# The first transfers of a transformer-layer kernel in another order

## What was changed

For the first sequence, SyncE issues x tiles 0 to 2, the identity and BCM as before. It then waits for block 0 to be scaled before it issues tile 3 and the first constants, waits for the latent weights to land before the remaining constants and tile 4, and waits for the u columns of group 0 before tiles 5 to 7. For both sequences GpSimd loads the 128 u columns of group 0 by themselves in one transfer with a semaphore of its own, right behind the latent columns; the other 384 u columns follow in two halves. The matmuls of group 0 wait for the new semaphore, those of group 1 for the old one.

```diff
+    WU0 = sig("w_u0_in", 16)
...
                     load_bc_mix(s)
-                    for n in range(2, 5):
-                        load_x(s, n)
+                    load_x(s, 2)
+                    e.wait_ge(*XN.at(s, 0))
+                    load_x(s, 3)
                     e.dma_start(out=CST[:, 0:C_IDENT], in_=cst_d[:, 0:C_IDENT]).then_inc(*CSTD.tick(0))
+                    e.wait_ge(*WIN[0].at(s))
                     e.dma_start(out=CST[:, C_IDENT + 128:NCST_SB], in_=cst_d[:, C_IDENT + 128:NCST_SB]).then_inc(*CSTD.tick())
+                    load_x(s, 4)
+                    e.wait_ge(*WU0.at(s))
                     for n in range(5, 8):
                         load_x(s, n)
...
             def u_mm(s, c, t):
                 if c == 0 and t == 0:
+                    e.wait_ge(*WU0.at(s))
+                if c == 1 and t == 0:
                     e.wait_ge(*WIN[1].at(s))
...
             def load_w_in(s, grp):
+                if grp == 1:
+                    e.dma_start(out=w_in_f[:, :, 0:128], in_=w_in_v[:, :, 0:128]).then_inc(*WU0.tick(s))
+                    for c in range(0, 8, 4):
+                        i = e.dma_start(out=w_in_f[:, c:c + 4, 128:512], in_=w_in_v[:, c:c + 4, 128:512])
+                        i.then_inc(*WIN[1].tick(s, c) if c < 4 else WIN[1].tick(s))
+                    return
                 for c in range(0, 8, 4):
```

## The computation

```python
proj = rms_norm(x, ln_mix_g) @ w_in          # 1024 -> 1440 columns
lru_x, lru_g, q_lat, kv_lat, k_rope = split(proj)
xc = depthwise_conv(lru_x, ...)              # 4 taps along the sequence
y_lru = gelu(lru_g) * (rg_lru(xc, forward) + rg_lru(xc, backward))
y_mla = attention(q(q_lat), k(kv_lat, k_rope), v(kv_lat))
h = x + concat(rms_norm(y_lru), rms_norm(y_mla)) @ w_o
h = h + (silu(g) * val) @ w_down             # g, val = conv(rms_norm(h) @ w_up)
out = rms_norm(h, final_norm_g)
```

## Baseline

| | before |
|---|---|
| time, median of 2 runs | 2092.29 us (2091.99 to 2092.59) |
| the profiled execution | 2092.12 us |
| its span, slowest of 8 cores | 2090.5 us (others from 2080.6) |
| TensorE matmul busy | 1864.6 us, 89% |
| VectorE / ScalarE / GpSimd busy | 1421.0 / 1283.6 / 389.3 us |
| chain that ended last: TensorE | 75% of the span |
| chain that ended last: DMA | 2% of the span |

### Its profile

One profiled execution on the slowest core, in us unless ns is written; L12 is line 12 of the kernel. 1 busy time (PEld: TensorE's weight loads), 2 busy tenths in 40 slices (PEclk: granted clock), 3 DMA queues, 4 the chain that ended last, 5 costly groups with the idle time before them and its releaser, 6 DMA issues.

```text
span 2090.5 us, 26986 instructions; the slowest of 8 cores (2080.6 to 2090.5 us)
## 1 busy us (share of the span) xinstructions
PE 1864.6 (89%) x9056; PEld 821.6 (39%) x9056; DVE 1421.0 (68%) x1309; ACT 1283.6 (61%) x1367; POOL 389.3 (19%) x574
## 2 busy tenths in 40 slices
PE   3676689999899999999976666999999999999998
PEld 1422333333444444444443223333344444444443
DVE  2769855555878889853256997455568798888322
ACT  3599889999354444421166997999974544444111
POOL 2600260000311111110053005300022111111000
PEclk8878799999999999999998777999999999999999
DMA  8300130000845555529351001200037355553332
GB/s 230 44 1 0 22 50 1 1 1 1 245 123 56 56 56 61 61 43 246 109 164 23 0 1 31 41 1 0 1 81 243 63 59 61 61 56 39 121 109 101
DMA packets 132886, 139.10 MB, mean 67 GB/s; under 512 B 95760, under 2 KB 102544, under 8 KB 132752
## 3 DMA queue, kind: packets, MB, share of 16 engines
q0 software_dynamic: 107648, 47.07, 19.8%
q1 hardware_dynamic: 25104, 90.31, 13.2%
HBM read 148.76 MB, written 33.55 MB: 87 GB/s over the span
## 4 chain that ended last, share of the span: by engine, by line
PE 75%; ACT 7%; issue 6%; DVE 5%; POOL 4%; DMA 2%; DVEq 0%; POOLq 0%; ACTq 0%
PE ps L574 29%; PE ps L589 15%; PE ps L516 11%; PE ps L528 11%; PE ps L448 3%; DMA w_in_f<-w_in 2%; PE ps L441 2%; DVE h1t L1040 2%; PE ps L465 1%; ACT ra L741 1%; ACT a L760 1%; PE ps L508 1%; DVE hn L1050 1%; ACT ra L754 1%; PE ps L494 1%
## 5 line engine op out<-in xcount | busy, mean ns | idle before, releaser
L574 PE MATMUL ps<-hnT,wupb 128*128 128x512 bf16 x2816 | 608.8, 379 | 2.7 <-ACT hnT L799 2.7
L789 ACT ACTIVATE PT<-ps 128x1536 bf16<-128x1536 f32 x342 | 460.0, 1552 | 5.2 <-PE ps L516 4.9
L574 PEld LDWEIGHTS ps<-hnT,wupb 128*128 128x128 bf16 x2816 | 275.3, 98 | 333.8 <-issue 3.0
L808 ACT ACTIVATE acc<-ps,CST 128x1024 f32<-128x1024 f32 x176 | 211.3, 1200 | 269.2 <-PE ps L574 269.2
L1022 DVE RECIPROCAL rden<-ps 64x512 f32<-64x512 f32 x64 | 215.0, 3359 | 212.3 <-PE ps L528 212.3
L516 PE MATMUL ps<-QT,KT 96*128 96x512 bf16 x1024 | 279.1, 381 | 5.4 <-ACT KT L782 3.1
L528 PE MATMUL ps<-PT,VA 128*128 128x512 bf16 x1024 | 279.6, 381 | 0.0
L1062 DVE SCALAR_TENSOR_TENSOR acc<-ps,CST,acc 128x1023 f32<-128x1023 f32 (+1 forms) x176 | 225.2, 1280 | 51.5 <-ACT acc L808 46.9
L1066 DVE SCALAR_TENSOR_TENSOR acc<-ps,CST,acc 128x1023 f32<-128x1023 f32 (+1 forms) x176 | 225.8, 1283 | 19.5 <-DVE acc L1062 1.4
L822 ACT ACTIVATE ysq<-yo 128x1024 bf16<-128x1024 f32 x32 | 33.8, 1057 | 268.3 <-DVE yo L1086 268.3
L1297 POOL DMA_DIRECT2D wupb<-w_up x88 | 78.1, 894 | 467.0 <-PE ps L574 418.7
(11 more groups left out here) (134 smaller groups left out, 2285.3 us busy)
## 6 DMA issues: line engine op xcount, KB each, us to landing
wupb<-w_up POOLq DMA_DIRECT2D x88, 256.0 KB, 5.7
xt<-x SPq DMA_DIRECT2D x32, 512.0 KB, 10.6
xr<-x SPq DMA_DIRECT2D x32, 512.0 KB, 6.5
out<-h1t SPq DMA_DIRECT2D x32, 512.0 KB, 4.1
hr<-out SPq DMA_DIRECT2D x32, 512.0 KB, 4.8
out<-yo SPq DMA_DIRECT2D x32, 512.0 KB, 3.2
wdbA<-w_down POOLq DMA_DIRECT2D x22, 256.0 KB, 7.3
wdbB<-w_down POOLq DMA_DIRECT2D x18, 256.0 KB, 7.9
```

The lines of the kernel that those rows point to most:

```text
L574: i = e.matmul(bank(part * 4 + t), wupb[j % 2][:, k, part * 128:(part + 1) * 128], hnT[:, k, t * 512:(t + 1) * 512], start=k == 0, stop=k ...
L789: e.activation(out=PT[u % 3][:, 0:n, :], in_=PS[:, 3 * (u % 2):3 * (u % 2) + n, :], func=AF.Exp).then_inc(*EXPD.tick(s, u))
L808: i = e.activation(out=acc[part][:, hf * HT:(hf + 1) * HT].rearrange("p (a b) -> p a b", a=2), in_=PS[:, part * 4 + hf * 2:part * 4 + hf * ...
```

## Expected

It took a full DMA, leaving TensorE waiting for weights, as the bound until 44 us. First u matmul 16 us earlier, about 2 us given back, leaves 14: 2092 - 14 = 2078 us, range 2068 to 2090.

## Timing with the edit

The kernel now needs 0.57% less time.

The changed kernel takes 2081.55 us, median of nine runs (2078.64 to 2082.48); the kernel before, run beside it, 2092.7 us, median of eight. The ratio is 0.9943, with a 95% interval of 0.9932 to 0.9954: 0.57%, or 11.9 us, faster (9.6 to 14.2); the two medians by themselves differ by 11.2 us.

What follows compares the result with a forecast made beforehand.

Steps and rivals of the forecast that it cites:

- The total: Whole kernel: 14 us faster, from 2092 to 2078 us; within 2% was given a chance of 0.98.
- a full DMA, not the work: Until 44 us TensorE waits for weights because the DMA is full: 267 GB/s at share 1.06 in 20 to 30 us.
- Latent weights near 17 us, 8 to 9 us earlier: Start of kernel: with about 4.0 MB to land at 267 GB/s, the latent weights land near 17 us instead of 25.6.
- First u matmul near 28 us, 16 us earlier: After the latent weights: 6 us for remaining transfers, 4 us for tile 4's processing, then first u matmul near 28 us.
- Tiles 5 to 7, issued late, give 2 us back: After the first u matmul: late x tiles 5 to 7 and 1.5 MB of remaining u columns cost about 2 us.
- what was at stake: First 50 us, gross: 9.7 and 10.6 us of TensorE idle time plus 1.8 us lost to the lower clock, 22 us.
- The rest shifts as a block: From 60 us on, TensorE is busy 8.93 of 10 us and DMA has room, so the 14 us gain stays.
- The other way named: Held x tiles become the new wait and tile 5 starts later than before: some 2095 us; slower by over 2%: 0.01.
- My sum: Timing of the early transfers: about 4.0 MB up to the latent weights takes 15 us at 267 GB/s.

## Looking back

### Why the prediction was right in its total and wrong on the way

**The main cause.** The kernel before lost its time because x tiles ran ahead of the weights: twelve of sixteen had been issued before the latent weights landed, and the u columns, sharing the DMA with them, came only at 44 us. With one line added to the kernel before, a wait for the latent weights ahead of x tile 5, the u columns landed at 35 us, the first u matmul moved from 44.9 to 37.6 us (means of the eight cores) and the time fell to 0.9935 of before (0.9912 to 0.9958), as much as with the whole change (0.9943). With the u columns split off alone it came to 0.9982 (0.9956 to 1.0007).

**The total.** The forecast was 14 us, measured were 11.9 (9.6 to 14.2). That is inside the range, but a range of 2068 to 2090 us takes in any gain from 2 to 24 us, and two of the steps below missed. That a full DMA, not the work, bounded this stretch was right: the order of the transfers alone, with the same work on every engine, moved the first u matmul by 7 to 8 us.

**Latent weights near 17 us, 8 to 9 us earlier: right, and worth nothing here.** They came at 17.7 instead of 26.4 us (means). With the u columns split and only tiles 5 and later held they came at 24.8 us, and the kernel was as fast, at 0.9940 of before.

**First u matmul near 28 us, 16 us earlier: wrong; it came at 37.1 us, 7.8 us earlier.** The step that failed let the rest of the constants, tile 4 and the first u columns land within 6 us of the latent weights, and then gave tile 4 another 4 us to be squared, scaled and transposed. Tile 4's square began 10.8 us behind the landing of the latent weights, not 6: 768 KB of other u columns, most of which I had left out, shared the way, and so did the tiles from 5 on, issued from 22.8 us. And the 4 us followed a single tile through the engines as if nothing else stood on it. ScalarE squares tile 4 ahead of copying out block 0's latents, and tile 5 ahead of block 1's, and TensorE does not begin a block before the copy of the last one. So the late tile 4 held up the second block (30.8 us, against 30.1 before), and the third, which precedes the first u matmul, came behind it at 34.8 us; on four of the eight cores it waited for the square of tile 5 on top. With the squares one block later on ScalarE the third block came 3.8 us earlier and the first u matmul at 34.6 us, which shows this order as the carrier; issuing tile 4 sooner brought the second block to 25.7 us but left the third at 34.7 us, as tile 5 then bound it.

**Tiles 5 to 7, issued late, give 2 us back: wrong in sign.** From the first u matmul to block 5's latents took 11.2 us before and 9.1 after. Of these 2.1 us, 1.5 lie in the u matmul group itself (3.2 us before and 1.7 after, from its start to the next latent matmul): on the slowest core it took 3.57 us at a granted clock of 0.50, the lower level of 1.2 GHz, behind 10.6 us of idle time, and takes 1.89 us now at 1.00, 2.4 GHz. I had put this loss among what was at stake and left it out of the sum. The Trainium skill ("TensorE: Matmul & The Clock Gate", "Part 1: The HAM clock gate") states that an idle TensorE drops to the lower of these two clocks; the trace agrees, at 0.50. One group that ran fast before is slow now: the second block's latents, behind the new 8.5 us of idle time, take 2.93 us, against 1.68 before. The granted clock is counted as 1.00 in both of these stretches, and what slows the group no run here shows.

So an error of 8 us in the step to the first u matmul and one of 4 us in this one partly cancelled, and that the total came near is in part luck.

**The rest shifts as a block: right.** From block 5's latents to the first LRU gate took 48.7 us before and 48.4 after. The gate came 10.1 us earlier, and the mean span of the cores is 10.1 us shorter. The reason given, a TensorE busy 8.93 of 10 us from 60 us on, held only to 80 us; from there to 100 us it was busy 5.9 of 10 us in the kernel before, and the shift stayed whole even so.

**The other way named, held tiles as the new wait, at some 2095 us: half right.** They did become the wait, with 8.5 us of idle time ahead of the second block. But the second block came only 0.7 us later than before (30.8 against 30.1 us, means), because TensorE had been idle for 9.7 us in the kernel before, ahead of the first block; the 10.6 us of idle time ahead of the u matmuls are gone.

What stays open: whether the split and later constants add anything to the one wait (0.9943 for the whole change, 0.9940 with the split and one wait, and 0.9935 with the one wait lie within each other's intervals), and whether an order exists in which neither weights nor tiles make TensorE wait.

### What to carry to other kernels

A load queue whose only brake is the freeing of its buffers can run far ahead of the weights with which it shares the DMA; here one wait that ties it to the first weights brought the whole gain of a careful reordering. Before counting an earlier transfer as a gain, follow the first consumer through the program order of every engine on the way: here the tile that looked harmless to hold stood ahead of a copy that TensorE needed. And an idle time that moves is not removed: 9.7 us ahead of the first block became 8.5 us ahead of the second.

### What was not expected of the hardware

A small transfer issued early is not early: the same 256 KB of u columns, issued at 3.5 us, landed after 36.8 us with the x tiles running ahead and after 19.3 us with them held. The Trainium skill ("DMA: Bandwidth & Descriptors", "Queues, rings and completion order") says that each DMA engine takes turns between the queues that have work for it; the traces agree in that tiles on SyncE's queue slow weights on GpSimd's, and 36.8 against 19.3 us is the size of it here.

At a DMA share above 1 the GB/s still differ. For the kernel before with the one wait added, busy time by stretch of 5 us shows (stretch, length, PE, PEld, DVE, ACT, POOL, PEclk, DMA share, GB/s)

```profile
25.00:30.00 5.00, 4.59 (x19) 2.41 (x20) 0.70 (x2) 0.51 (x1) 0.00 (x0) 1.00 1.14 172
30.00:35.00 5.00, 1.76 (x14) 0.99 (x12) 1.19 (x1) 1.52 (x4) 0.19 (x1) 0.89 1.03 328
35.00:40.00 5.00, 4.83 (x19) 2.46 (x20) 2.23 (x3) 4.48 (x13) 2.41 (x8) 0.50 1.02 335
```

172 GB/s where SyncE's queue had just started again beside the casting loads of the weights, 335 GB/s where these had landed (near 35 us) and x tiles alone were left; but it was 328 already in the stretch between, when the last u columns were still on their way. Part of the lower figure is a matter of counting: the profile counts casting loads as written, in bf16, which is half of what is read (4.13 MB for their queue from 0 to 120 us, the sum of the sizes as written). My sum took 267 GB/s throughout. How the rest of the difference comes about no run here shows.
